# State-space outputs in two parts, table turns beside the taps, and two more raw weight places behind the tape

## The chip, the cores and the metric

One Trainium2 chip, all 8 cores. Each core runs the same program on its own inputs: the prompt shifted so that the core's 128 tokens come last, and one sequence of the sample group. The metric is the device time in microseconds of the slowest core. A core has TensorE (matmuls), VectorE, ScalarE, GpSimd (called POOL in the profile), SyncE (SP, which issues most transfers) and 16 DMA engines that all queues share. Each engine takes its instructions in the order in which the program gives them.

## What is computed

One decoder layer for 1024 prompt tokens and, for each of 8 sequences, 4 new tokens; 1024 features wide.

```python
h = rms_norm(x, norm_pre_mix);  proj = h @ w_in
xa, u, q, k, v, gates = jnp.split(proj, SPLITS, axis=-1)
ya = rglru_branch(xa, ...)      # width-4 convolution, two block-diagonal sigmoid gates, linear scan
yb = s5_branch(u, ...)          # complex diagonal state space, 32 groups x 64 states, then GELU and GLU
yc = dilated_window_attention(q, k, v, k_past, v_past)   # 12 heads, three (window, dilation) groups
merged = g0 * (ya @ w_proj_a) + g1 * (yb @ w_proj_b) + g2 * (yc @ w_proj_c)
x = x + rms_norm(merged @ w_out, norm_post_mix)
ff = jnp.square(relu(rms_norm(x, norm_pre_mlp) @ mlp_w1)) @ mlp_w2
x = x + rms_norm(ff, norm_post_mlp)
```

The outputs are x of both groups, the new states of the convolution, the scan and the state space, and the new keys and values.

## The kernel before

**Stages.** Weights come as a stream of tiles of 128 output features (512 KB each). The first 22 are the *tape*: u (4 tiles), xa (6), k and v (12), computed for all 1028 tokens; SP stores each scaled result to memory. Then come the *own products*, only for the core's own 132 tokens: q (6), gates (24), GLU, the three projections, out and the two MLP products. A tape product multiplies two halves of weight and input (`w_hi`, `w_lo`, made by ScalarE and VectorE from the raw weight). The first `EARLY` = 8 own products, numbers 0 to 7, use the raw weight itself, so its place is busy until the product is done; from number 8 on weights are split again.

**The order of work** is written out by hand in the list `PROG`, which every engine walks. A tape tile has four parts of two k-tiles each; one part is a *tick*, so tile n has ticks 4n to 4n + 3, and tick 88 is own product 0. Side work is put behind a tick with `_at`, or behind an own product with `_late` and, for ticks from 88 on, `AFTER_TAPE`.

**The state space** (ticks 31 to 59) runs in six chunks of 3, 3, 3, 3, 2 and 2 pairs of groups. For each: `turn` transposes the input table into PSUM banks 6 and 7, and ScalarE copies it out (`wtt`, line 882); `taps` makes the short convolution's kernel in the same banks, ScalarE copies it to `kpad` (line 889), and SP spreads it into the Toeplitz tiles `toep` with eight transfers; `states` multiplies u (`uch`, loaded by SP) with the turned table (line 1697), VectorE reads banks 6 and 7 (released at line 1339) and scans; `out` multiplies `toep` and `uch` (line 1712), then the states and the output table (line 1716), and ScalarE applies the GELU (`yg`, line 894). With chunk c's states at tick t = 34 + 4c, its turn is at t - 3, its taps at t - 2 and its output at t + 5, in front of the turn of chunk c + 2. VectorE's part of chunk c ends with the tables of chunk c + 2.

**The recurrence** (LRU) takes six row tiles: `conv` (VectorE, line 1007 and 1010), `gate_r` and `gate_i` (TensorE lines 1727 and 1736, ScalarE lines 796 to 798, 904, 913 and 914), `gated` (VectorE 1367, 1369), `root` (ScalarE 918, 919, with a table load), `scan` (VectorE 1377, 1382). It begins at `s5_end` (tick 60); gate_r of tiles 0 to 5 is at 4, 9, 14, 20, 27 and 30 ticks behind it, and conv n + 1 at the same tick as gate_r n.

**Around the tape's end.** At part 3 of the last tile SP stores tiles 20 and 21; a store waits for `scaled`, VectorE's scaling of that tile (lines 1276 and 1278), which for the last tile stands at own product 0. Raw weights live in four places of `w_raw`; SP asks for tile n + 3 at tape tile n, so that tiles 22, 23 and 24 are in place at the tape's end, and `weights_due` asks for the rest. POOL's `tape_end` (behind own product 1) loads the new keys and values, pair 1 of the heads into `stage` and some tables. Its `lru_end` (behind product 5) waits for the last scan and loads pair 0 into `kv0`, whose place the LRU used. `far_k` (line 704) of pair 0 stands behind product 7, the first attention scores (line 1810) behind product 9. `h_parts` splits the own input for products 8 and up, on ScalarE (803, 804) and VectorE (1409). POOL loads the sample group's cache in seven steps, one at `s5_end` and one at each `root`.

```python
                elif name == "tile" and item[2] == 3:
                    if n:
                        store(n - 1)
                    if n == T_U:
                        u_ready()
                    if n == NTAPE - 1:
                        store(n)
```

Of the kernel before, what the change touches and what calls it, by code (L numbers as in the profile page):

```python
# [111 lines left out]
RAW, RAW_S, RAW_H, RAW_E = 4, 1, 5, 5  # L112
# [6 lines left out]
MIDDLE_RAW = [*range(RAW), *range(RAW + RAW_S + RAW_H, RAW + RAW_S + RAW_H + RAW_E), RAW]  # L119


def raw_slot(i):
    if i < I_GLU:
        return i % RAW
    return (i - I_OUT) % (RAW + RAW_S + RAW_H) if i >= I_OUT else MIDDLE_RAW[(i - I_GLU) % len(MIDDLE_RAW)]

# [61 lines left out]
S5_TICK, S5_STEP = 34, 4  # L188
for _c in range(S5_N):
    _t = S5_TICK + S5_STEP * _c  # L190
    _at(_t - 3, "turn", _c)
    _at(_t - 2, "taps", _c)
    _at(_t, "states", _c)
    _at(_t + S5_STEP + 1, "out", _c)
_at(_t - 2, "decay", 0)
_t += S5_STEP + 2
# [29 lines left out]
_late(EARLY - 3, "lru_end", "h_parts")  # L226
# [53 lines left out]
def hybrid_layer(nc, t):  # L280
    v, s, pe, gp = nc.vector, nc.scalar, nc.tensor, nc.gpsimd
    with ExitStack() as ctx:
# [130 lines left out]
        lb = [lb0, at("S", "lb1", [P, NL], off=LB1_AT)]  # L413
        tail_hi = at("S", "tail_hi", [P, KD, P], F32R, 80256)
        kv = [kv0[:], stage[:, :, 0:T]]
# [27 lines left out]
        def raw(i):  # L443

            x = raw_slot(i)
            if x >= RAW + RAW_S + RAW_H:
                return raw_e[:, x - RAW - RAW_S - RAW_H]
            return w_raw[:, x] if x < RAW else raw_s[:, x - RAW] if x < RAW + RAW_S else raw_h[:, x - RAW - RAW_S]
# [8 lines left out]
        def flat(x):  # L457
# [5 lines left out]
        w_in = sems("w_in", RAW + RAW_S + RAW_H + RAW_E)  # L463
# [11 lines left out]
        s5_wt, s5_rx, s5_turned, s5_wtt, s5_taps, s5_kpad, s5_v, s5_v_read, s5_us, s5_st, s5_out, s5_y = (  # L475
            sem("s5_" + x) for x in ("wt", "rx", "turned", "wtt", "taps", "kpad", "v", "v_read", "us", "st", "out", "y"))
# [59 lines left out]
        def _(sy):  # L536
# [21 lines left out]
            def u_load(c):  # L558
                j0, nj = S5_JS[c]
                wait(sy, s5_out, c - 1)  # L560
                for tau in range(L):
                    sy.dma_start(uch[tau * GC:(tau + 1) * GC, c % 2, 0:2 * nj, 1:C + 1],
                                 t["u_d"][:, tau * C:(tau + 1) * C].rearrange("(g c) k -> c g k", c=GC)[:, 2 * j0:2 * (j0 + nj)]
                                 ).then_inc(ug_in[c % 2], 16)
# [27 lines left out]
            asked = NTAPE + RAW - 2  # L592
# [7 lines left out]
            for item in PROG:  # L600
                name, n = item[:2]
                if name == "tile" and item[2] == 0:
                    weight(n + RAW - 1)
# [7 lines left out]
                elif name == "taps":  # L611
                    sy.wait_ge(s5_kpad, n + 1)
                    wait(sy, s5_out, n - 1)
                    for tau in range(L):
                        off = (L - 1 - tau) * GC
                        nj = S5_JS[n][1]
                        sy.dma_start(toep[tau * GC:(tau + 1) * GC, n % 2, 0:2 * nj], kpad[:, 0:2 * nj, off:off + P]).then_inc(toep_in[n % 2], 16)
                elif name == "out" and n + 2 < S5_N:
                    u_load(n + 2)
                elif name == "own" and LAST_TILE[n] < I_GLU:  # L620
                    weights_due(LAST_TILE[n])
                elif name == "pv":
                    if n > 1:

                        sy.wait_ge(sa_pv, 1)
                        for x in range(n - 2, RAW_E if n == HP - 1 else n - 1):
                            weight(I_GLU + RAW + x)
                elif name == "late_loads":
                    sy.wait_ge(lru_h, T_XA)
                    sy.dma_start(t["ya"], ya[:]).then_inc(ya_out, 16)  # L630

                    sy.wait_ge(low_made["h"], len(K_PAIRS))
                    sy.wait_ge(whole_made["h"], len(K_PAIRS))
                    sy.wait_ge(own_mm, EARLY)
                    sy.dma_start(x_own[:], t["x"][:, :, F0:N]).then_inc(x_own_in, 16)
                    for i in range(I_GLU + RAW + RAW_E, NSTREAM):
                        if i == I_GLU + RAW + RAW_E:

                            sy.wait_ge(at_pv, HP)
                        if i == I_OUT + RAW + RAW_S:  # L640

                            sy.wait_ge(merged_n, 2 * KD)
                        weight(i)
# [9 lines left out]
        def _(pool):  # L653
# [54 lines left out]
            for item in PROG:  # L708
# [14 lines left out]
                elif name == "root":  # L723
                    if n + 2 < T_XA:
                        lru_load(n + 2)
                    cache_load(n + 1)
                elif name == "tape_end":
# [4 lines left out]
                    pair_load(1)  # L732
# [4 lines left out]
                elif name == "lru_end":  # L737
# [3 lines left out]
                    pair_load(0)  # L741
# [258 lines left out]
        def _(dve):  # L1000
# [312 lines left out]
            def s5_prepare(c):  # L1313

                j0, nj = S5_JS[c]
                wait(dve, s5_out, c - 1)
# [292 lines left out]
        def _(te):  # L1609
# [92 lines left out]
            def outputs(c):  # L1702
                j0, nj = S5_JS[c]
                te.wait_ge(toep_in[c % 2], 16 * L * (c // 2 + 1))
                te.wait_ge(s5_st, c + 1)
# [3 lines left out]
                out = [[ps[:, 6 + a, OC * j:OC * (j + 1)] for a in range(2)] for j in range(nj)]  # L1709
                for j in range(nj):  # L1710
                    for a in range(2):
                        pe.matmul(out[j][a], toep[:, c % 2, 2 * j + a], uch[:, c % 2, 2 * j + a, own_chunks], start=(j == 0), stop=False)
# [214 lines left out]
            SIDE_STEPS = {"turn": turn, "taps": taps, "states": states, "out": outputs, "scores": att_scores, "vT": att_values,  # L1927
# [160 lines left out]
```

## Time and profile before

| | us |
|---|---|
| median of 3 runs (range) | 692.08 (691.57 to 693.62) |
| the profiled execution | 691.41 |
| its span on the slowest core, core 2 | 689.3 |
| TensorE busy | 606.6 (88%) |
| VectorE busy | 485.7 (70%) |
| ScalarE busy | 295.4 (43%) |
| POOL busy | 42.5 (6%) |

The profile shows one execution, on the slowest core, in us from its first instruction. "Busy" is the time in which an engine has an instruction in work; a busy TensorE need not run at its full clock, which is why the granted clock stands beside it (1.00 is 2.4 GHz, 0.50 is 1.2 GHz). "Idle before" is charged to what ended the wait. The six cores not named below span 676.1 to 686.5 us; the slowest sets the time.

### The profile page before, as it was taken

What the parts mean: (1) busy time and instruction counts of PE and PEld (TensorE: products, weight loads), DVE (VectorE), ACT (ScalarE), POOL (GpSimd) and SP (SyncE); (2) the same over time, 40 slices, a digit from 0 to 9 for tenths busy, and PEclk for the clock granted to TensorE, in tenths of its full rate; (3) what the DMA queues carried; (4) which work ended last, traced back from release to release, by engine and by line L of the source; (5) the groups of instructions that cost most, each with busy time, mean ns of one, the idle gap of its engine ahead of it and who ended that gap; (6) DMA issues with size and microseconds to landing.
All of it is one profiled execution on the core that took longest, in us unless ns stands there. A gap on an engine that the chain in (4) does not pass through costs nothing.

```text
span 689.3 us, 12198 instructions; the slowest of 8 cores (676.1 to 689.3 us)
## 1 busy us (share of the span) xinstructions
PE 606.6 (88%) x4846; PEld 553.6 (80%) x4846; DVE 485.7 (70%) x1021; ACT 295.4 (43%) x504; POOL 42.5 (6%) x64
## 2 busy tenths in 40 slices
PE   2799999969999999999967369999999679887995
PEld 2699999869899998898946237679999678776995
DVE  2889999898878637677874815445625569999883
ACT  4730101111111203866667525436513566776771
POOL 0000000000000011222103021120000000000000
PEclk9999999987898999999987669999999999998998
DMA  8706274423332445545449552633894969889940
GB/s 230 256 22 138 58 147 115 86 54 70 92 72 86 112 129 172 146 133 135 122 140 315 176 207 94 212 125 128 270 288 152 313 252 334 254 285 292 290 164 32
DMA packets 47352, 115.45 MB, mean 167 GB/s; under 512 B 10896, under 2 KB 20432, under 8 KB 47296
## 3 DMA queue, kind: packets, MB, share of 16 engines
q1 hardware_dynamic: 42816, 98.55, 47.1%
q0 software_dynamic: 4480, 16.12, 8.0%
q8 instruction: 39, 0.64, 0.4%
q14 instruction: 17, 0.14, 0.1%
HBM read 99.72 MB, written 12.84 MB: 163 GB/s over the span
## 4 chain that ended last, share of the span: by engine, by line
PE 56%; DVE 23%; issue 8%; ACT 6%; DMA 6%; SPq 1%; POOL 0%; DVEq 0%; ACTq 0%; POOLq 0%
PE ps L1626 22%; PE ps L1792 8%; PE ps L1768 7%; PE ps L1797 4%; DVE xc L1010 3%; DMA x_raw<-in_x 2%; PE ps L1853 2%; DVE xc L1382 2%; PE ps L1897 2%; DVE sums L1428 2%; PE ps L1716 1%; DVE ext_lo L1102 1%; DMA raw_h<-in_w 1%; PE ps L1876 1%; DVE hid_hl L1409 1%
## 5 line engine op out<-in xcount | busy, mean ns | idle before, releaser
L1626 PE MATMUL ps<-xg_hi,w_hi 128*128 128x344 f32 x528 | 119.8, 336 | 18.3 <-DVE w_lo L1102 12.9
L1626 PE MATMUL ps<-xg_lo,w_hi 128*128 128x344 f32 x528 | 115.7, 329 | 0.0
L1626 PE MATMUL ps<-xg_hi,w_lo 128*128 128x344 f32 x528 | 114.9, 327 | 0.0
L1626 PEld LDWEIGHTS ps<-xg_hi,w_hi 128*128 128x128 f32 x528 | 90.6, 197 | 27.7 <-DVE w_lo L1102 13.2
L1626 PEld LDWEIGHTS ps<-xg_lo,w_hi 128*128 128x128 f32 x528 | 92.3, 196 | 0.0
L1626 PEld LDWEIGHTS ps<-xg_hi,w_lo 128*128 128x128 f32 x528 | 91.8, 195 | 0.0
L757 ACT ACTIVATE w_hi<-w_raw 128x1024 fp32r<-128x1024 f32 x45 | 47.2, 1051 | 68.1 <-PE ps L1626 67.6
L1428 DVE TENSOR_REDUCE sums<-ps 128x132 f32<-128x264 f32 x64 | 27.5, 429 | 30.2 <-PE ps L1797 29.9
L1792 PE MATMUL ps<-h_hl,w_hi 128*128 128x264 f32 x200 | 31.3, 300 | 7.7 <-DVE w L1102 7.7
L1102 DVE TENSOR_TENSOR w_lo<-w_raw,w_hi 128x1024 fp32r<-128x1024 f32 x22 | 26.8, 1220 | 11.5 <-ACT w_hi L757 11.5
L894 ACT ACTIVATE yg<-ps 128x102 f32<-128x102 f32 (+1 forms) x6 | 1.5, 249 | 76.9 <-PE ps L1716 76.9
L1102 DVE TENSOR_TENSOR w<-w_raw,w_hi 128x1024 bf16<-128x1024 f32 x23 | 28.2, 1231 | 8.6 <-ACT w_hi L757 8.5
L1792 PEld LDWEIGHTS ps<-h_hl,w_hi 128*128 128x128 f32 x200 | 26.5, 194 | 9.4 <-issue 9.3
L1792 PE MATMUL ps<-hid_hl,ext_hi 128*128 128x264 f32 x176 | 28.3, 306 | 0.3 <-issue 0.2
L1102 DVE TENSOR_TENSOR ext_lo<-raw_h,ext_hi 128x1024 bf16<-128x1024 f32 x21 | 25.2, 1218 | 2.4 <-ACT ext_hi L757 2.4
L1102 DVE TENSOR_TENSOR ext_lo<-w_raw,ext_hi 128x1024 bf16<-128x1024 f32 x18 | 21.9, 1220 | 6.8 <-ACT ext_hi L757 6.8
L1768 PEld LDWEIGHTS ps<-h_own,w_raw 128*128 128x128 f32 x128 | 17.1, 214 | 10.8 <-issue 10.8
L1792 PE MATMUL ps<-h_hl,ext_hi 128*128 128x264 f32 x144 | 21.8, 293 | 4.1 <-DVE ext_lo L1102 4.1
L1792 PEld LDWEIGHTS ps<-hid_hl,ext_hi 128*128 128x128 f32 x176 | 24.2, 201 | 0.6 <-DVE ext_lo L1102 0.3
L757 ACT ACTIVATE ext_hi<-raw_h 128x1024 fp32r<-128x1024 f32 x21 | 21.9, 1052 | 4.8 <-PE ps L1797 2.4
L1768 PE MATMUL ps<-h_own,w_raw 128*128 128x132 f32 x128 | 18.1, 306 | 6.5 <-DMA w_raw<-in_w 6.5
L1010 DVE SCALAR_TENSOR_TENSOR xc<-lx,lru_par,xc 128x1031 f32<-128x1031 f32 x18 | 23.3, 1294 | 0.6
(338 smaller groups left out, 1172.3 us busy)
## 6 DMA issues: line engine op xcount, KB each, us to landing
w_raw<-in_w SPq DMA_DIRECT2D x86, 512.0 KB, 5.6
raw_h<-in_w SPq DMA_DIRECT2D x35, 512.0 KB, 5.9
out_keep<-stage SPq DMA_DIRECT2D x18, 514.0 KB, 5.5
x_raw<-in_x SPq DMA_DIRECT2D x8, 514.0 KB, 11.0
raw_s<-in_w SPq DMA_DIRECT2D x7, 512.0 KB, 6.2
lx<-out_keep POOLq DMA_DIRECT2D x6, 512.0 KB, 4.4
stage<-out_keep POOLq DMA_DIRECT2D x6, 512.0 KB, 5.6
kv<-out_keep POOLq DMA_DIRECT2D x6, 512.0 KB, 4.3
```

The source lines that it names most:

```text
L757: s.activation(flat(parts_of(i)[0])[:, 0:cols], raw(i)[:, 0:cols], ACT.Copy).then_inc(w_half, 1)
L1010: step(v.scalar_tensor_tensor(out=out, in0=a, scalar=x, in1=b, op0=op, op1=op2))
L1102: v.tensor_tensor(lo, raw(i)[:, 0:cols], hi.bitcast(F32), ALU.subtract).then_inc(low_weight, 1)
L1382: step(v.tensor_tensor_scan(out=x[:], data0=a[:], data1=b[:], initial=0.0, op0=ALU.mult, op1=ALU.add))
L1409: v.tensor_tensor(to, source, hi.bitcast(F32), ALU.subtract).then_inc(low_made[name], 1)
L1428: v.tensor_reduce(sums[:, e % SUMS], got, AXIS.X, ALU.add).then_inc(own_sum, 1)
L1626: mm = pe.matmul(set_piece(b, q), w[:, b, k], x[:, k, piece], start=(k == 0 and part == 0), stop=(k == KD - 1 and part == 2))
L1768: mm = pe.matmul(ps[:, BANK[e], 0:M], w[:, w0 + k], WHOLE[kind][:, k], start=(k == 0), stop=(k == kts - 1))
L1792: pe.matmul(ps[:, BANK[e], 0:2 * M], w_h[:, w0 + k], hl[:, KD * x + k].rearrange("p a n -> p (a n)"), start=(x == 0 and k == 0), stop=False)
L1797: mm = pe.matmul(ps[:, BANK[e], 0:M], w_l[:, w0 + k], whole[:, KD * x + k], start=False, stop=(x == len(parts) - 1 and k == kts - 1))
L1853: mm = pe.matmul(out[:, cols], vn[0:k, 4 * c + x, rows], pt[0:k, a, P * (2 + c) + RQ * x:P * (2 + c) + RQ * x + RQ], start=False, stop=(c ...
L1897: mm = pe.matmul(ps[0:HQ, 6 + half, 0:AW // 2], pts[0:m, j], vc[:, j, cols] if j < KT else vnew[:, half], start=(j == 0), stop=(j == KT))
```

## The change

1. **Places in order.** The states of chunk 1 move from tick 38 to 39, and those of all later chunks by one tick too. Turn and taps of a chunk both stand one tick ahead of its states. The output is cut in two: `toeplitz` (the own part, line 1712's matmuls) one tick behind the next chunk's states, and `out` (the state part) one tick behind that. A new semaphore `s5_toep` lets SP's loads of `uch` and `toep` and VectorE's `s5_prepare` go on after the first part. The last output is at tick 61, so `s5_end` and the whole LRU stand one tick later; gate_r 4 and conv 5 pass from tick 87 to 88, behind own product 0.
2. **Raw places.** Two more (`raw_x`), for tiles 22 and 23, in memory that the state space's results held. SP asks for tiles 24, 25 and 26 at tape tiles 19, 20 and 21, and for tiles 22 and 23 at gate_r 4, after waiting for the stores of y and the states.
3. **Behind the tape.** Pairs 0 and 1 of the keys and values change places (0 into `stage` at `tape_end`, 1 into `kv0` at `lru_end`); `h_parts` moves from behind product 5 to behind product 2; the cache's loads are issued two steps at each of the first three roots.

```diff
-RAW, RAW_S, RAW_H, RAW_E = 4, 1, 5, 5
+RAW, RAW_S, RAW_H, RAW_E, RAW_X = 4, 1, 5, 5, 2
...
-MIDDLE_RAW = [*range(RAW), *range(RAW + RAW_S + RAW_H, RAW + RAW_S + RAW_H + RAW_E), RAW]
+MIDDLE_RAW = [*((x - RAW_X) % RAW for x in range(RAW)), *range(RAW + RAW_S + RAW_H, RAW + RAW_S + RAW_H + RAW_E), RAW]
...
 def raw_slot(i):
+    if i < NTAPE:
+        return i % RAW
+    if i < NTAPE + RAW_X:
+        return RAW + RAW_S + RAW_H + RAW_E + i - NTAPE
     if i < I_GLU:
-        return i % RAW
+        return (i - RAW_X) % RAW
...
-S5_TICK, S5_STEP = 34, 4
-for _c in range(S5_N):
-    _t = S5_TICK + S5_STEP * _c
-    _at(_t - 3, "turn", _c)
-    _at(_t - 2, "taps", _c)
+S5_TICKS = (34, 39, 43, 47, 51, 55)
+for _c, _t in enumerate(S5_TICKS):
+    _at(_t - 1, "turn", _c)
+    _at(_t - 1, "taps", _c)
     _at(_t, "states", _c)
-    _at(_t + S5_STEP + 1, "out", _c)
-_at(_t - 2, "decay", 0)
-_t += S5_STEP + 2
+    _next = S5_TICKS[_c + 1] if _c + 1 < S5_N else _t + 4
+    _at(_next + 1, "toeplitz", _c)
+    _at(_next + 2, "out", _c)
+_at(S5_TICKS[-1] - 2, "decay", 0)
+_t = S5_TICKS[-1] + 4 + 2
...
-_late(EARLY - 3, "lru_end", "h_parts")
+_late(2, "h_parts")
+_late(EARLY - 3, "lru_end")
...
+        raw_x = at("S", "raw_x", [P, RAW_X, KD * P], off=SIZE["S"] - 4 * RAW_X * KD * P)
...
-        kv = [kv0[:], stage[:, :, 0:T]]
+        kv = [stage[:, :, 0:T], kv0[:]]
...
-                wait(sy, s5_out, c - 1)
+                wait(sy, s5_toep, c - 1)
...
-            asked = NTAPE + RAW - 2
+            asked = NTAPE + RAW_X + RAW - 2
...
-                    weight(n + RAW - 1)
+                    weight(n + RAW - 1 + (RAW_X if n + RAW > NTAPE else 0))
...
-                elif name == "out" and n + 2 < S5_N:
+                elif name == "toeplitz" and n + 2 < S5_N:
                     u_load(n + 2)
+                elif name == "gate_r" and n == L // 2:
+
+                    sy.wait_ge(y_out, 16 * L)
+                    sy.wait_ge(st_out, 32)
+                    for x in range(RAW_X):
+                        weight(NTAPE + x)
...
-                    cache_load(n + 1)
+                    if n < T_XA // 2:
+                        cache_load(2 * n + 1)
+                        cache_load(2 * n + 2)
...
-                    pair_load(1)
+                    pair_load(0)
...
-                    pair_load(0)
+                    pair_load(1)
...
-                wait(dve, s5_out, c - 1)
+                wait(dve, s5_toep, c - 1)
...
-            def outputs(c):
+            def output_places(c):
+                return [[ps[:, 6 + a, OC * j:OC * (j + 1)] for a in range(2)] for j in range(S5_JS[c][1])]
+
+            def outputs_own(c):
+
                 j0, nj = S5_JS[c]
                 te.wait_ge(toep_in[c % 2], 16 * L * (c // 2 + 1))
-                te.wait_ge(s5_st, c + 1)
                 for bank in (6, 7):
                     free(bank)
...
-                        pe.matmul(out[j][a], toep[:, c % 2, 2 * j + a], uch[:, c % 2, 2 * j + a, own_chunks], start=(j == 0), stop=False)
+                        mm = pe.matmul(out[j][a], toep[:, c % 2, 2 * j + a], uch[:, c % 2, 2 * j + a, own_chunks], start=(j == 0), stop=False)
+                mm.then_inc(s5_toep, 1)
+
+            def outputs_state(c):
+                j0, nj = S5_JS[c]
+                te.wait_ge(s5_st, c + 1)
+                out = output_places(c)
                 for j in range(nj):
```

## Rows read from the trace of the kernel before

**Rows 1.** Busy PE, PEld, DVE, ACT, POOL by stretch; clock, DMA share, GB/s.
```profile
112.00:262.00 150.00, 141.82 (x1148) 135.28 (x1148) 111.44 (x247) 23.60 (x40) 5.74 (x10) 0.90 0.38 95
...
345.00:406.00 61.00, 34.43 (x241) 27.27 (x240) 36.98 (x63) 34.37 (x62) 11.95 (x16) 0.73 0.64 209
```

**Rows 2.** Span and mean granted TensorE clock of two cores.
```profile
core 0: 688.2 us, clock 0.946
...
core 2: 689.3 us, clock 0.937
```

**Rows 3.** Waits of TensorE, 112 to 262 us: total, times, longest.
```profile
PE ps L1712 <- DVEq L1339: 6.2, 3, 5.5
PE ps L1666 <- ACT yg L894: 1.8, 4, 0.5
```

**Rows 4.** Waits of TensorE, 345 to 406 us.
```profile
PE ps L1810 <- POOL far_k L704: 11.2, 1, 11.2
PE ps L1768 <- DMA w_raw<-in_w: 6.5, 2, 4.3
PE ps L1792 <- DVE w L1102: 6.3, 2, 5.2
```

**Rows 5.** Chain of waits: start, length, what; six whole tape tiles.
```profile
50.21 68.06 PE ps L1626 x432
```

**Rows 6.** Timeline of TensorE around the outputs: start, length, instruction [idle before].
```profile
153.31 2.71 PE L1712 MATMUL ps<-uch,toep 128*128 128x17 f32 x12 [5.46 <-DVEq L1339]
155.95 2.75 PE L1716 MATMUL ps<-st,rx 64*128 64x17 f32 x24
...
199.82 1.52 PE L1716 MATMUL ps<-st,rx 64*128 64x17 f32 x24
```

**Rows 7.** Busy time of two short stretches, columns as in group 1.
```profile
202.00:208.00 6.00, 6.00 (x49) 5.54 (x48) 5.29 (x15) 1.96 (x4) 0.00 (x0) 0.72 0.52 131
...
360.00:363.00 3.00, 0.00 (x0) 0.00 (x0) 0.00 (x0) 2.95 (x5) 1.22 (x2) 0.50 0.99 276
```

**Rows 8.** Timeline of VectorE, a tape weight's low half.
```profile
148.22 1.22 DVE L1102 TENSOR_TENSOR w_lo<-w_raw,w_hi 128x1024 fp32r<-128x1024 f32 x1
```

**Rows 9.** Groups of ScalarE, 112 to 262 us: busy, mean ns, idle before.
```profile
L882 ACT ACTIVATE wtt<-ps 128x768 f32<-128x768 f32 (+1 forms) x6 | 4.5, 742 | 26.5 <-PE ps L1666 26.5
```

**Rows 10.** Timeline of TensorE from the tape's end to the first scores.
```profile
345.41 0.50 PE L1736 MATMUL ps<-xc,lru_w 128*128 128x7 f32 x4
...
363.55 5.28 PE L1768 MATMUL ps<-h_own,w_raw 128*128 128x132 f32 x32 [4.29 <-DMA w_raw<-in_w]
...
401.67 1.22 PE L1810 MATMUL ps<-kv,q_sb 64*128 64x256 f32 x4 [11.18 <-POOL far_k L704]
```

**Rows 11.** Timeline of VectorE at the tape's end.
```profile
350.75 3.95 DVE L1010 SCALAR_TENSOR_TENSOR xc<-lx,lru_par,xc 128x1031 f32<-128x1031 f32 x3
...
355.71 0.50 DVE L1278 TENSOR_TENSOR stage<-ps,rstd 128x340 f32<-128x340 f32 x1
```

**Rows 12.** Waits of SP's own queue, 325 to 385 us.
```profile
SPq L550 <- DVE stage L1278: 32.4, 2, 18.2
```

**Rows 13.** Chain of waits from 340 to 406 us.
```profile
356.62 6.80 DMA w_raw<-in_w
...
390.92 2.32 DVE xc L1382
...
394.45 5.10 DMA kv<-out_keep
```

**Rows 14.** Groups of ScalarE, 345 to 406 us.
```profile
L798 ACT ACTIVATE lx<-ps,lru_half 64x512 f32<-64x512 f32 x4 | 2.7, 683 | 0.1
...
L919 ACT ACT_TABLE_LOAD x2 | 2.6, 1283 | 0.0
...
L913 ACT ACTIVATE lb<-la,lru_k 128x1031 f32<-128x1031 f32 x2 | 2.5, 1246 | 0.1
...
L803 ACT ACTIVATE h_hl<-h_own 128x264 fp32r<-128x264 f32 x4 | 1.6, 407 | 0.0
```

More of the change, by code:

```diff
@@ L445, in raw @@
             x = raw_slot(i)
+            if x >= RAW + RAW_S + RAW_H + RAW_E:
+                return raw_x[:, x - RAW - RAW_S - RAW_H - RAW_E]
             if x >= RAW + RAW_S + RAW_H:
@@ L460, in hybrid_layer @@
         ps = ctx.enter_context(nc.psum_tensor("ps", [P, 8, 512], F32))
-        w_in = sems("w_in", RAW + RAW_S + RAW_H + RAW_E)
+        w_in = sems("w_in", RAW + RAW_S + RAW_H + RAW_E + RAW_X)
         w_half, w_used = sem("w_half"), sem("w_used")
@@ L474, in hybrid_layer @@
         us_zero, us_in, ug_in, toep_in = sem("us_zero"), sem("us_in"), sems("ug_in", 2), sems("toep_in", 2)
-        s5_wt, s5_rx, s5_turned, s5_wtt, s5_taps, s5_kpad, s5_v, s5_v_read, s5_us, s5_st, s5_out, s5_y = (
-            sem("s5_" + x) for x in ("wt", "rx", "turned", "wtt", "taps", "kpad", "v", "v_read", "us", "st", "out", "y"))
+        s5_wt, s5_rx, s5_turned, s5_wtt, s5_taps, s5_kpad, s5_v, s5_v_read, s5_us, s5_st, s5_toep, s5_out, s5_y = (
+            sem("s5_" + x) for x in ("wt", "rx", "turned", "wtt", "taps", "kpad", "v", "v_read", "us", "st", "toep", "out", "y"))
         y_out, st_out, z_in = sem("y_out"), sem("st_out"), sem("z_in")
@@ L612, in _ @@
                     sy.wait_ge(s5_kpad, n + 1)
-                    wait(sy, s5_out, n - 1)
+                    wait(sy, s5_toep, n - 1)
                     for tau in range(L):
@@ L1708, in outputs @@
                 own_chunks = slice(C + 2 - OC, C + 2)
-                out = [[ps[:, 6 + a, OC * j:OC * (j + 1)] for a in range(2)] for j in range(nj)]
+                out = output_places(c)
                 for j in range(nj):
                     for a in range(2):
-                        pe.matmul(out[j][a], toep[:, c % 2, 2 * j + a], uch[:, c % 2, 2 * j + a, own_chunks], start=(j == 0), stop=False)
+                        mm = pe.matmul(out[j][a], toep[:, c % 2, 2 * j + a], uch[:, c % 2, 2 * j + a, own_chunks], start=(j == 0), stop=False)
[3 more added lines that the diff above has]
+                te.wait_ge(s5_st, c + 1)
+                out = output_places(c)
                 for j in range(nj):
@@ L1925, in total @@
                 mm.then_inc(done, 1)
-            SIDE_STEPS = {"turn": turn, "taps": taps, "states": states, "out": outputs, "scores": att_scores, "vT": att_values,
+            SIDE_STEPS = {"turn": turn, "taps": taps, "states": states, "toeplitz": outputs_own, "out": outputs_state, "scores": att_scores, "vT": att_values,
                           "pT": att_turn, "pv": att_out}
```

1 line of the change is left out of this document (added).

## Prediction

> **What bounds the kernel now.** I read the table by stage first, then the waits of TensorE in the two stages that the change touches, then timelines, and last the chain of waits. All times are core 2's, the slowest [rows 2]. TensorE is busy almost throughout the tape and attention, so a stage is worth what TensorE idles in it and what a low clock costs it. Two stages stand out [rows 1]: the state-space stage (112 to 262 us), busy for 141.8 of 150 us but at a mean clock of 0.90, and the stage behind the tape (345 to 406), busy for only 34.4 of 61 us at 0.73. In the first, the reader is to see 6.2 us of waits for line 1339 (the read of banks 6 and 7), 5.5 of them at once, and 1.8 for the GELU [rows 3]. In the second: 11.2 us for the first `far_k`, 6.5 for raw weights, 6.3 for split weights [rows 4].
>
> **State-space stage, work that stays.** A quarter tile takes 68.06/24 = 2.84 us at full clock [rows 5]. Thirty of them lie between the first turn (118.1) and tick 61, 85 us; the small matmuls add some 34 us at full clock (24 output matmuls 1.52 [rows 6]). Before, this took until 258.4, 140.3 us, so with 8.2 us of waits about 12.5 us is the price of half clock: the 24 output matmuls of chunk 0, soon after the wait of 5.46, took 2.75 [rows 6].
>
> **Splitting the outputs.** No matmul is added. Both halves of an output came right behind each other and in front of the next turn, some 4 us of narrow work, and the clock fell beside three such groups (one is in [rows 7]) as well as after the long wait. Now they are 2.84 us apart. I take the falls as gone: 12.5 us gained. The bounds are 0 (every group still falls) and 12.5; I take the upper end because groups of 2 us (the last two outputs) had none.
>
> **The second chunk later.** VectorE's `w_lo` of tile 10 stands behind the states and tables of chunk 0 and starts at 148.22 [rows 8]. One tick later TensorE comes to the read of banks 6 and 7 with 2.84 us of tile 10 in between, but tile 10 itself now waits for that `w_lo`. VectorE is 1.0 us later too, by the first new gap: `w_lo` ends at 150.5, tile 10's first quarter runs to 153.4, the read comes at 154.1. Left of the 5.5 us are 0.9 + 0.9; later chunks add about 1.6 in the same two places. Gain about 8.2 - 3.4 = 4.8, the GELU waits (a tick away now) included.
>
> **Turn beside taps.** The taps write the banks that the turn wrote, so they now wait for ScalarE's copy `wtt`: 0.74 us on average [rows 9] plus hand-over, about 0.9. Six of them are 5.4 us of new idle time; behind TensorE everything waits. From 0 (copy hidden, which program order excludes) to 1.3 each (ScalarE in a weight copy); I take 0.9. What comes free is a tick between turn and taps, hidden work. The net: 12.5 + 4.8 - 5.4 = 11.9, less about one for short hand-overs and less the 0.5 by which the first LRU gate waits: **10.3 us earlier at the end of the tape**, 335.1 instead of 345.4 [rows 10]. SP's Toeplitz loads, state loads (now after the Toeplitz half) and stores move by a tick and land a tile ahead of their readers: nothing.
>
> The Trainium skill, page "TensorE: Matmul & The Clock Gate", section "A second HAM failure mode: psum-queue depth-cycling", says that frequent short idles between groups of matmuls make the clock swing. That speaks against the six new gaps; the trace shows falls beside narrow groups with waits of 0.45 us in them. By that rule the clock's 12.5 us would not all come back (the second rival).
>
> **LRU one tick later.** Gates, scans and convolutions all move by 2.84 us against the tape. The fifth row tile's first gate (`gate_r` 4) passes from tick 87 to own product 0, behind its matmuls, on the in-order TensorE. On VectorE the last tape tile's scaling now precedes convolution 5 (0.8 + 3.95 us [rows 11]) but follows scan 3, itself 2.84 later, and another tile's scaling (1.4) has slipped before gated 3. Before it ended 10.8 us after the tape (at 356.2 [rows 11]); now 10.8 - 5.0 + 2.8 + 1.4 = 10.0 after: at 345.
>
> **The two new raw places.** Own products 0 and 1 now read tiles 22 and 23, which SP issues at `gate_r` 4. In SP's queue that item stands behind both last stores, and the stores wait for the scalings, 18.2 us at the longest [rows 12]. So where tiles 22 to 24 used to be in place when the tape ended, and product 0 began 1.5 us after it, product 0 now waits for: scaling (345), store, tile 27, then tile 22. In the trace the first weight behind the store landed 6.80 us after its issue [rows 13], 7.2 after the store's. Tile 22 is one transfer further back: 0.52 MB at 276 GB/s [rows 7] is 1.9 us. It lands at 345 + 9 = **about 354: TensorE idles 19 us behind the tape**. Bounds of that landing: 7.2 us (no cost for the place in the queue) and 10.8; I take 9.
>
> **From there to the attention.** Before: product 3 started at 363.55, the last scan ended near 393.5 [rows 10, 13], then the pair's load (5.1), `far_k` and the scores at 401.67. Now, with durations of ScalarE's groups [rows 14] and of VectorE's passes over 1031 columns (1.2): product 0 at half clock 2.6 and gate_r 4 1.9 (358.4); products 1 and 2 and gate_i 4 (363.3); ScalarE's second gate 2.1 and two passes 2.5 (367.9); `h_parts`, moved ahead, 2.5 and a copy (370.7); gate_r 5 2.4, gated 4 beside it (373.1); root 3.4 (376.5); copies, table, gate_i 5 and two passes 6.6 (383.1); weight 30 high, then low on VectorE, gated 5, 4.6 (387.7); root 3.4 (391.1); weight 31 high and low, one sum, and weight 32's halves behind a gate copy with its table, 4.9 (396.0); scan 5.8 (**401.8**). That is 8.3 us later than before, although the tape ended 10.3 earlier.
> What comes back: pair 0 goes to `stage`, loaded at `tape_end`, so its 5.1 us are no longer behind the LRU's end [rows 13]. But `far_k` stands in POOL's queue behind `lru_end`, which waits for the last scan, and behind three DMA issues: 401.8 + 0.2 + 1.6 + 1.8 + 0.2 = 405.6. `h_parts` early and cache loads early (seven pairs within three roots) end no wait of TensorE [rows 4]: nothing; DMA load in the LRU stage rises, with its buffers a tile ahead. Scores start at 405.6 against 401.67: **4 us later**. From there TensorE is busy and nothing changes.
>
> **The other cores.** Core 0 spans 688.2 against 689.3 [rows 2] but lost less clock in the first stage, so it gains about 3.5 less there; it would end near 690.5, still below core 2's 693.3.
>
> **The sum.** The profiled execution took 691.41 us with a span of 689.3. -10.3 (tape) + 18.6 (LRU end against the tape's) - 4.3 (pair load) = +4.0: 695.4. The median of the runs is 0.7 above that execution: **696 us**.
>
> **Rivals.**
> 1. Faster: the load is early after all. If the last tile's scaling follows the tape's end directly (1.5 us, not 10), tiles 22 and 23 land 8.5 us earlier and so does the LRU's end, and the 10.3 us of the first stage hold: 687.5. It decides from a scaling that ends 4 us or less after the tape (half the gain: 692). For it: the scaling itself takes 1.3 us. Against it: scan 3 stands before it in VectorE's order, and the scaling before it ended at 10.8. Chance 0.2.
> 2. The clock does not come back: each of the five or six turn-and-taps groups with its 0.9 us gap makes it fall as the mildest output group did: a mean clock of 0.72 over 202 to 208 us [rows 7] is 6 x 0.28 = 1.7 us lost. Five of them are +8: 704. For it: narrow matmuls and a gap in 2.7 us. Against: turns and taps had no fall beside them alone. Chance 0.15. The Trainium skill's rule above would give this case.
> 3. Even: tile 22 lands like the first weight (7.2), and `h_parts` hides in the wait for product 0's successors (2.5 us off the LRU's chain): -4.3, 691.7. This is also the case in which the two parts do what they say and one pays the other. Chance 0.15.
>
> The forecast has 0.5. About 0.3% (2.1 us) is what a measurement can tell from no change: 690.0 to 694.2 is "same". Slower (0.6) is 0.45 of the forecast's 0.5 and rival 2; same (0.2) is rival 3 and the forecast's low edge; faster (0.2) is rival 1. The range, 687.5 to 703, reaches rival 1's time and almost rival 2's.
>
> **What would show it.** Right: tape ends 8 to 11 us earlier; no wait for line 1339 above 1 us; six waits of about 0.9 us of the taps for `wtt`; a mean clock above 0.95 in the first stage; one wait of 15 us or more of the first own product for its raw weight, the largest of TensorE; no long wait of `far_k` for a pair; last scan 65 us or more after the tape. Wrong: the first raw weight there within 12 us, a scan 5 that ends before 397, or a clock of 0.90 or less again between taps and states. If other cores than 2 set the time, the sum shifts by up to 3 us.

## The result and the profile after

The changed kernel takes **705.34 us** (median of 4 runs, 704.98 to 706.72) against 691.91 us beside it: a ratio of 1.0193, 95% interval 1.0171 to 1.0214. It is slower, as forecast, but by 13.4 us and not by 4, and above the forecast's range. The profiled execution took 705.45 us, its span is 703.4 us, and its slowest core is core 1. Taken again on another occasion, the same kernel had 702.96 us (below), so some 2.4 us of the result belong to the occasion (the hour or the chip).

Span and clock of three cores, as in [rows 2]. Core 2, the slowest before, is now the fastest; core 1 is the slowest, 2.5 us above core 3 (700.9):

```profile
core 0: 697.1 us, clock 0.937
core 1: 703.4 us, clock 0.936
core 2: 692.2 us, clock 0.943
```

Both stages on core 1, columns as in [rows 1]. The first has its full clock back (0.90 before, on core 2). The second is no better than before:

```profile
112.00:262.00 150.00, 140.22 (x1213) 131.98 (x1212) 119.14 (x257) 25.55 (x41) 6.18 (x10) 1.00 0.39 102
345.00:411.00 66.00, 33.83 (x229) 27.60 (x230) 34.29 (x56) 32.50 (x57) 8.82 (x13) 0.71 0.51 153
```

Waits of TensorE from 112 to 262 us, answering to [rows 3] (total, times, longest). Line 1697 is the taps, 1644 the tape, 1357 VectorE's read of banks 6 and 7, 1763 a gate's tails (its last seven columns, which go into a bank of the tape):

```profile
PE ps L1697 <- ACT wtt L900: 5.5, 6, 1.0
PE ps L1644 <- DVE w_lo L1120: 1.8, 2, 1.2
PE ps L1733 <- DVEq L1357: 1.4, 3, 0.6
PE ps L1763 <- DVE stage L1296: 1.1, 1, 1.1
```

The six waits for `wtt` are there with 5.5 us (forecast 5.4), and the one wait of 5.5 us is gone. From 262 to 342 us there is one wait, which had no counterpart before:

```profile
PE ps L1644 <- ACT lx L922: 4.1, 1, 4.1
```

It costs more than its length. In this wait the granted clock fell to 0.50 (1.2 GHz), and the tape's next quarter took 5.2 us instead of 2.84. TensorE on core 2 of the same kernel taken again:

```profile
299.95 1.20 PE L1644 MATMUL ps<-xg_hi,w_hi 128*128 128x344 f32 x3 [4.13 <-ACT lx L922]
...
304.38 0.96 PE L1644 MATMUL ps<-xg_hi,w_lo 128*128 128x344 f32 x3
305.17 0.63 PE L1644 MATMUL ps<-xg_hi,w_hi 128*128 128x344 f32 x3
```

Half clock here lasts 3.4 or 6.8 us on each of the eight cores. The kernel before, e4 and e13, which have neither the later ticks nor this wait, have none on any core between 292 and 312 us.

From 342 to 409 us, answering to [rows 4]. Line 1795 is the own products with whole weights, 1819 those with split ones, 1837 the scores:

```profile
PE ps L1795 <- DMA raw_x<-in_w: 15.4, 1, 15.4
PE ps L1819 <- DVE w L1120: 10.4, 2, 5.5
PE ps L1837 <- POOL far_k L720: 7.8, 1, 7.8
PE ps L1754 <- ACT la L816: 2.7, 1, 2.7
```

SP's timeline shows where the 15.4 us come from (start, length, instruction). It waits for 13.26 us in the last two stores; only then do weight 27 and the two for `raw_x` go out:

```profile
336.38 13.26 SPq L560 DMA_DIRECT2D out_keep<-stage  x2
349.68 0.43 SPq L553 DMA_DIRECT2D w_raw<-in_w  x1
350.21 1.23 SPq L553 DMA_DIRECT2D raw_x<-in_w  x2
```

And the chain of waits of core 1, which begins at that transfer and ends at the first scores:

```profile
350.21 5.97 DMA raw_x<-in_w
356.31 3.86 PE ps L1795 x16
...
401.62 2.32 DVE xc L1400
404.62 1.06 POOL kv L695 x2
...
406.30 1.81 POOL far_k L720
408.36 1.23 PE ps L1837 x4
```

The transfer takes 5.97 us, product 0 begins at 356.3, the last scan at 401.6 (forecast of its end 401.8; it ends near 404), and the scores at 408.4, against 401.67 on core 2 [rows 10].

To compare kernels without hanging on one core, I use the median over the eight cores of the profiled execution for four numbers: the tape's end (start of product 0 less its wait), the start of product 0, the start of the first scores, and what is left from there to the end. Where gate_r 4 stands at tick 87 (before, e4, e7 to e14 and e16), the first column holds its 1.5 us too.

| kernel | time, ratio to before (95%) | tape ends | product 0 | scores | rest |
|---|---|---|---|---|---|
| before | 692.1 | 343.1 | 343.1 | 398.5 | 284.7 |
| changed | 705.34, 1.0193 (1.0171-1.0214) | 338.9 | 356.1 | 408.5 | 290.0 |
| e1 changed, again | 702.96, 1.0148 (1.0118-1.0179) | 340.0 | 357.1 | 409.5 | 288.9 |
| e2 weights early | 693.39, 1.0017 (0.9998-1.0037) | 339.7 | 340.1 | 399.4 | 289.1 |
| e3 state space only | 695.46, 1.0049 (1.0029-1.0069) | 339.1 | 339.1 | 404.6 | 286.0 |
| e4 behind the tape only | 701.78, 1.0130 (1.0098-1.0163) | 343.7 | 358.9 | 406.6 | 288.7 |
| e7 e2, gate_r 4 in the tape | 687.02 lowest | 340.0 | 340.0 | 389.4 | 294.2 |
| e8 four edits | 683.75 lowest | 340.1 | 340.1 | 390.0 | 291.0 |
| **e9 best** | **679.90, 0.9804 (0.9756-0.9851)** | 339.1 | 339.3 | 388.0 | 285.5 |
| e10 e9, outputs joined | 680.70, 0.9811 (0.9774-0.9848) | 339.8 | 339.8 | 388.4 | 285.4 |
| e11 e3, gate_r 4 in the tape | 694.63, 1.0017 (0.9997-1.0036) | 341.5 | 341.5 | 404.2 | 286.1 |
| e12 changed, gate_r 4 in the tape | 699.05, 1.0092 (1.0058-1.0125) | 341.1 | 356.4 | 407.1 | 288.2 |
| e13 e9, state space of before | 683.91, 0.9881 (0.9840-0.9923) | 344.6 | 344.9 | 392.8 | 286.1 |
| e14 e9, ring at place 0 | 682.39, 0.9860 (0.9826-0.9893) | 338.5 | 338.5 | 388.6 | 288.8 |
| e15 changed, gated earlier | 699.84, 1.0112 (1.0076-1.0149) | 337.2 | 353.3 | 405.7 | 288.3 |
| e16 e9, `h_parts` late | 681.93, 0.9847 (0.9805-0.9888) | 338.8 | 338.8 | 389.3 | 285.6 |

The runs e5 to e8 fell on an occasion when some cores held a lower clock (the kernel before had a median of 714.02 us there and a lowest of 689.65), so for e7 and e8 the table gives the lowest time. The steps of e5 and e7 come again in e9 to e14. e1 to e4, e5 to e8 and e9 to e16 ran on three different chips, and the kernel before had 692.73, 714.02, and 693.59 (e9 to e12) or 691.97 us (e13 to e16) beside them, so small steps are read from the columns on the right.

### The profile page after: what moved, and what is told of

The parts are those of the page before. It is cut to its first block, busy times and chain, and to the rows that moved or that the text cites. A ratio compares the mean times of both kernels' runs of the same rounds, so it can differ in the third digit from the quotient of the medians.

```text
span 703.4 us, 12193 instructions; the slowest of 8 cores (692.2 to 703.4 us)
## 1 busy us (share of the span) xinstructions
PE 606.2 (86%) x4846; PEld 553.6 (79%) x4846; DVE 485.8 (69%) x1021; ACT 295.8 (42%) x504; POOL 42.8 (6%) x64
## 4 chain that ended last, share of the span: by engine, by line
PE 54%; DVE 22%; ACT 8%; issue 7%; DMA 5%; SPq 2%; POOL 1%; DVEq 0%; ACTq 0%; POOLq 0%
PE ps L1644 21%; PE ps L1819 8%; PE ps L1795 8%; PE ps L1824 4%; DMA x_raw<-in_x 2%; PE ps L1880 2%; DVE xc L1028 2%; DMA raw_h<-in_w 2%; PE ps L1924 2%; DVE sums L1446 1%; DVE ext_lo L1120 1%; PE ps L1903 1%; DVE xc L1400 1%; DVE hid_hl L1427 1%; ACT L937 1%
## 5 line engine op out<-in xcount | busy, mean ns | idle before, releaser
L1644 PEld LDWEIGHTS ps<-xg_hi,w_hi 128*128 128x128 f32 x528 | 88.9, 194 | 34.0 <-DVE w_lo L1120 15.2
L1644 PE MATMUL ps<-xg_lo,w_hi 128*128 128x344 f32 x528 | 113.8, 325 | 0.0
L1644 PEld LDWEIGHTS ps<-xg_lo,w_hi 128*128 128x128 f32 x528 | 90.7, 193 | 0.0
L775 ACT ACTIVATE ext_hi<-w_raw 128x1024 fp32r<-128x1024 f32 x18 | 18.9, 1052 | 12.8 <-DMA w_raw<-in_w 7.3
L685 POOL DMA_DIRECT2D lx<-out_keep x6 | 3.5, 586 | 319.3 <-DVEq L1523 248.7
```

The lines of the kernel that those rows point to most:

```text
L775: s.activation(flat(parts_of(i)[0])[:, 0:cols], raw(i)[:, 0:cols], ACT.Copy).then_inc(w_half, 1)
L1644: mm = pe.matmul(set_piece(b, q), w[:, b, k], x[:, k, piece], start=(k == 0 and part == 0), stop=(k == KD - 1 and part == 2))
```

## The experiments

**e1, the changed kernel unaltered**, to see what belongs to the occasion.

> The changed kernel once more, unaltered, to see whether the granted clock of 0.81 that all cores show near 508 to 544 and 584 to 598 us belongs to it. Theory A (the schedule itself brings it): 0.81 again for 15 us or more on every core, 705 +- 2 us. Theory B (it came with the hour or the chip): little or none of it, and 696 +- 2 us, the blind forecast.

702.96 us: the time lies between the two theories, the clock is theory B's. In this profile no core is at 0.81 at any time; in the first one each core stood there for 18 to 45 us (last section). Without that the miss is 7 us, and it has other causes.

**e2, tiles 22 and 23 asked for ahead of the last two stores.**

```diff
                 elif name == "tile" and item[2] == 3:
+                    if n == NTAPE - 1:
+                        sy.wait_ge(y_out, 16 * L)
+                        sy.wait_ge(st_out, 32)
+                        for x in range(RAW_X):
+                            weight(NTAPE + x)
                     if n:
                         store(n - 1)
...
-                elif name == "gate_r" and n == L // 2:
```

> The changed kernel, with tiles 22 and 23 asked for ahead of the last two stores instead of at gate_r 4. Theory 1 (the loads stand in SP's queue behind the store that waits for the last scaling): TensorE's wait of 15.4 us before own product 0 goes below 3 us, gate_r 4 and the last scan come 8 to 12 us earlier, and the time falls by 7 to 12 us against the changed kernel. Rival: the LRU's chain on ScalarE and VectorE, not the load, ends the stage; the wait goes but turns up before the first attention scores, and the time falls by less than 3 us.

693.39 us, 9.6 less than e1. Product 0 starts 17 us earlier, but the scores only 10. The timeline of TensorE on core 1 shows what is late next:

```profile
340.10 2.04 PE L1794 MATMUL ps<-h_own,raw_x 128*128 128x132 f32 x16 [0.59 <-DMA raw_x<-in_w]
...
348.03 0.99 PE L1762 MATMUL ps<-xc,lru_w 128*128 128x7 f32 x4 [5.89 <-DVE stage L1295]
...
399.64 1.23 PE L1836 MATMUL ps<-stage,q_sb 64*128 64x256 f32 x4 [7.76 <-POOL far_k L719]
```

The gate's matmul behind product 0 is gate_r 4's. It waits 5.9 us for VectorE's scaling of the last tape tile, because it writes a bank that this tile holds. In the changed kernel this wait lay hidden behind the one for the weight. So the place in SP's queue costs 10 us at the scores, and a second cost of the change stands just behind it.

**e3, the state-space changes alone; e4, the rest alone.**

> The kernel before with the state-space part of the change alone: outputs in two parts, turn beside taps, second chunk a tick later, hence the LRU a tick later; raw places, pairs, h_parts and cache loads as before. Theory 1: state-space stage without half clock, 10 us earlier at its end; 4 us lost again where the tape waits for ScalarE to read gate_r 2's tails, and some more behind the tape because gate_r 4 is behind own product 0: 687 to 691 us. Rival (what the stage gains, a lower clock later takes back): 0.81 clock in the projections and 692 us or more.

> The kernel before with the rest of the change alone: two raw places, pairs 0 and 1 exchanged, h_parts and cache loads early; the state space, and so the LRU's ticks, as before (Toeplitz and state halves right behind each other). Theory 1: own product 0 waits 15 us or more for its raw weight, the pair's load no longer stands behind the last scan; 694 to 700 us, slower than before. Rival: the early pair pays for it, 692 us or less.

Neither came out as expected. e3 ends its tape 4 us earlier than before (1.5 of them because gate_r 4 no longer stands there) and starts the scores 6 us later: 695.46 us. With the ticks one later, gate_r 4 is behind the tape here too and waits 6.72 us for the scaling (core 1). e4 has the tape's end of before, the wait for the weight (14.9 us on core 1) and a longer rest (288.7 against 284.7): 701.78 us, above the upper end of what I expected. Something behind the scores costs 4 us as well.

**e5, the ring of weight places; e6, gate_r 2 earlier**, both on e2. Four weight places turn by two in the changed kernel. The out and MLP products still begin at place 0, which now comes free two products later. e5 lets them begin where a place is free first:

```diff
+LATE_RAW = [*((x - RAW_X) % RAW for x in range(RAW)), *range(RAW, RAW + RAW_S + RAW_H)]
...
-    return (i - I_OUT) % (RAW + RAW_S + RAW_H) if i >= I_OUT else ...
+    return LATE_RAW[(i - I_OUT) % len(LATE_RAW)] if i >= I_OUT else ...
```

> This is e2_early (tiles 22 and 23 asked for ahead of the last two stores, 693.39 us) with one more edit: the ring of raw weight places of the out and MLP products begins at the place that comes free first. In the trace of e2_early and e1_again the first two out products wait 2.4 us (put down to issue) and 2.2 us (for the raw weight), 4.6 together; in the kernel before they wait 0.6. Theory (the two rotated places make the first out weights be asked for two products late): both waits fall to about 0.6, 3 to 4 us less from the first scores to the end, 689.5 to 691. Rival (the first split weight and the sum of squares behind them set the time anyway): under 1 us less, 692.5 to 693.5.

> This is e2_early (693.39 us) with gate_r 2 one tick earlier (tick 74 instead of 75), so that its tails are not written into bank 5 in the quarter tile just ahead of the tile that needs that bank. Theory (the wait of 4.1 us of the tape for ScalarE's read of the tails, which the prediction did not have, moves everything behind it): the wait is gone, the tape ends 4 us earlier, and at least 3 us of it reach the end: 689.5 to 690.5. Rival (the recurrence's own chain on VectorE and ScalarE sets the first scores, and it runs on during the wait): tape ends 4 us earlier, scores less than 1.5 us earlier, 692 to 693.5.

Their times say nothing (710.61 and 712.64 us beside 714.02). e5's cores without a lower clock have a rest of 282.5 to 288.4 us, e2's 286.3 to 291.4, which speaks for the ring. e6 tells its answer by its waits, here of core 7 from 262 to 345 us: the later tick of gate_r 2 alone does not make the wait of 4.1 us. With gate_r 2 a tick earlier the tape still waits:

```profile
PE ps L1644 <- ACT lx L922: 3.9, 1, 3.9
```

VectorE's timeline gives another reason. In the changed kernel, core 1:

```profile
290.25 0.88 DVE L1294 TENSOR_TENSOR stage<-ps,rstd 128x688 f32<-128x688 f32 x1 [0.22 <-DVE xc L1028]
291.04 0.50 DVE L1296 TENSOR_TENSOR stage<-ps,rstd 128x340 f32<-128x340 f32 x1
291.46 1.22 DVE L1120 TENSOR_TENSOR w_lo<-w_raw,w_hi 128x1024 fp32r<-128x1024 f32 x1
292.60 1.23 DVE L1385 SCALAR_TENSOR_TENSOR xc<-lx,xc 128x1031 f32<-128x1031 f32 x1
293.74 1.23 DVE L1387 SCALAR_TENSOR_TENSOR la<-la,lb 128x1031 f32<-128x1031 f32 x1
```

and in the kernel before, core 2:

```profile
297.74 1.23 DVE L1367 SCALAR_TENSOR_TENSOR xc<-lx,xc 128x1031 f32<-128x1031 f32 x1 [0.23 <-DVE xc L1010]
298.89 1.22 DVE L1369 SCALAR_TENSOR_TENSOR la<-la,lb 128x1031 f32<-128x1031 f32 x1
300.03 0.86 DVE L1276 TENSOR_TENSOR stage<-ps,rstd 128x688 f32<-128x688 f32 x1
```

One tick later, `gated` 1 passed from tick 71 to 72, over a tile's edge, and now stands behind a scaling and a `w_lo`: 2.6 us. ScalarE's root 1 waits for it, ScalarE's read of gate_r 2 stands behind root 1, and tile 19 waits for that read.

**e7, gate_r 4 back at tick 87, on e2; e8, the edits of e2, e5, e6 and e7 together.**

```diff
-    _at(_t + _r, "gate_r", _m, (_t + _r) // 4)
+    _g = _t + _r - {4: 1}.get(_m, 0)
+    _at(_g, "gate_r", _m, _g // 4)
```

> This is e2_early (693.39 us) with gate_r 4 at tick 87, in the tape as before, instead of behind own product 0. Conv 5 stays at tick 88. Theory (the fifth row tile's chain begins about 4 us late behind product 0, at half clock, and all later root, scan and far_k steps follow): scores 3 to 4 us earlier, 689.5 to 690.5. Rival (VectorE, behind scan 3 and the last scaling, sets that chain): under 1 us, 692.5 to 693.5.

> The four edits together on the changed kernel: early tiles 22 and 23, ring begun at the free place, gate_r 2 and gate_r 4 one tick earlier. If the costs add (theory), 693.39 less 3.5 less 3.5 less 3 is 683.4 us, with 0.5 to 1 lost where they overlap: 683 to 686, clearly faster than the kernel before (692.7). Rival (one chain hides the others): 688 to 691.

In e7 the tape ends as in e2 and the scores start **10 us** earlier, more than either theory had: 389.4 against 399.4. On core 4, gate_r 4 runs at once, and what waits for the scaling is a later product, for 0.46 us:

```profile
337.68 0.50 PE L1763 MATMUL ps<-xc,lru_w 128*128 128x7 f32 x4
...
346.28 2.07 PE L1795 MATMUL ps<-h_own,w_raw 128*128 128x132 f32 x16 [0.46 <-DVE stage L1296]
```

The lowest times are 687.02 and 683.75 us, with all cores at 0.81 for some 110 us of the late stages. So, at the first scores and once the weights are early, one tick of one gate is worth as much as the weights' place in the queue.

**e9, the best version**: as e8, with gate_r 2 left alone, and `gated` and `root` of row tiles 1 and 3 at ticks 71 and 83, where they were before.

```diff
-    _at(_t + _r + _i + 1, "gated", _m)
-    _at(_t + _r + _i + 1, "root", _m)
+    _g = _t + _r + _i + (0 if _m in (1, 3) else 1)
+    _at(_g, "gated", _m)
+    _at(_g, "root", _m)
```

> The changed kernel with tiles 22 and 23 early, the ring begun at the free place, gate_r 4 back at tick 87, and gated and root of row tiles 1 and 3 one tick earlier (ticks 71 and 83, where the kernel before had them), so that on VectorE they stand ahead of the scaling and the split weight of the next tile instead of behind them. Theory: the wait of 3.9 to 4.1 us of tile 19 for ScalarE's read comes from these two (0.88 + 0.50 + 1.22 = 2.6 us ahead of gated 1), not from the place of gate_r 2; it falls to about 1.5 us, the tape ends 2.5 us earlier than in e8_all_four, and the fastest runs are at 681.5 to 683. Rival: the wait stays at 4 and the fastest runs stay at 683.7 to 685.

**679.90 us, 2.0% faster than the kernel before** and 3.3% faster than the changed one. The tape's wait falls to 2.7 us, by less than I had expected (1.5), so `gated` 1 explains 1.4 of the 4.1 us (core 4):

```profile
PE ps L1647 <- ACT lx L925: 2.7, 1, 2.7
```

The 2.7 us that are left stay open. gate_r 2 is still a tick later than before; its earlier tick together with that of `gated` 1 was tried only in e13, where all the ticks of the kernel before are back and this wait is gone.

**e10, both parts of each output at one tick again**, on e9.

```diff
-    _at(_next + 1, "toeplitz", _c)
+    _at(_next + 2, "toeplitz", _c)
```

> As e9_all_gated, but both parts of each state-space output at one tick again (the Toeplitz part moved one tick back, beside the state part). Theory (narrow matmuls in one piece of about 4 us let the clock fall, the split brought it back): half clock returns for stretches between 118 and 262 us, 3 to 9 us are lost to it there on most cores, and the tape ends that much later; 3 to 6 us slower than e9. Rival (the later places, away from the turns, were what brought the clock back, or the wait of 5.5 us that is gone): no half clock, within 1 us of e9.

The same time (680.70). From 118 to 262 us, core 3 of e10, where most clock was lost (columns as in [rows 1]), and then core 3 of e9:

```profile
118.00:262.00 144.00, 136.25 (x1167) 130.32 (x1165) 112.02 (x248) 25.62 (x41) 5.85 (x10) 0.96 0.42 97
```

```profile
118.00:262.00 144.00, 134.24 (x1173) 125.70 (x1172) 113.44 (x250) 25.84 (x43) 6.18 (x10) 1.00 0.43 100
```

The other seven cores of e10 have 0.99, all of e9 have 1.00. So the joined outputs do let the clock fall again, but for 1.7 us on seven cores, and 5.1 on one; the kernel before lost 8.5 to 15.4. With the outputs at their new places and the long wait gone, most of the clock is back without the cut in two. Which of these two brought it was not tried apart, nor what the cut alone would give at the old places.

**e11 and e12, gate_r 4 alone**, on e3 and on the changed kernel.

> As e3_state_space_only (state-space changes alone, 695.46 us), but with gate_r 4 at tick 87, in the tape. Conv 5 stays at tick 88. Theory (it is gate_r 4's step over the tape's end that turned the gain of the state-space stage into a loss): first scores 8 to 10 us earlier than in e3, at 393 to 397 us; 686 to 689 us, faster than the kernel before by 3 to 6 us. Rival (the scaling of the last tile, the convolution and the pair load behind the recurrence set it): under 3 us less than e3, 692.5 to 695.

> The changed kernel (702.96 us in e1_again) with gate_r 4 alone at tick 87; tiles 22 and 23 are still asked for behind the last two stores. Theory of the prediction (product 0 waits 17 us for its weight, and gate_i 4 stands behind products 1 and 2, so that an earlier gate_r 4 cannot help while the weight is late): 700 to 702.5 us, under 3 us less. Rival (the two costs add): the 6.4 us that the same step gave with early weights, 696 to 697.5 us.

e11 gains little over e3 (694.63 against 695.46; ratios 1.0017 and 1.0049, whose intervals touch): with gate_r 4 right, the raw weights are late. On core 1:

```profile
353.49 3.86 PE L1779 MATMUL ps<-h_own,w_raw 128*128 128x132 f32 x16 [7.02 <-DMA w_raw<-in_w]
```

They are asked for behind the stores, which wait for the scaling, as before; a tape that ends earlier only waits longer. With the two raw places, once they are filled in time, this wait is gone (the line at 346.28 in e7 above has 0.46 us). e12 gains 3.9 us over e1, between the two theories. The three limits (weights, gate_r 4, scaling) lie side by side. Taking away one shows the next.

**e13, the state space of before on e9's rest; e14, e9 without the ring.**

> The best version (e9_all_gated, 679.9 us) with the state-space stage and the recurrence's ticks of the kernel before: only the raw places (asked for early), the ring, and the changes behind the tape. Gates, gated and roots are at the ticks of the kernel before. Theory A (the state-space changes give about 4 us at the tape's end, the rest of e9's gain comes from the early weights and from the pair): 683 to 686 us. Theory B (as the prediction had it, the state-space changes give 10 us): 689 to 691 us. Theory C (they give nothing once the late stage is right): 680 to 681 us.

> e9_all_gated with the ring of the out and MLP products begun at place 0 again, as in the changed kernel. Theory (the raw places' rotation delays the first two out weights): the first scores start as in e9, the time from there to the end grows from 285.5 us (median of the cores) to about 289; 682.5 to 684 us. Rival: under 1 us more than e9, 680 to 681.

e13 has 683.91 us: beside the rest of e9 the state-space changes are worth **4.0 us** (5.3 by the ratios to before, whose intervals just overlap), theory A. Its tape ends 5.5 us later than e9's. e14 confirms the ring: the scores start nearly as in e9 (388.6 and 388.0), and the rest is 3.3 us longer (2.5 in the time), at the first out product. Core 1 of e14:

```profile
526.01 5.50 PE L1796 MATMUL ps<-merged,w_raw 128*128 128x132 f32 x32 [4.06 <-issue]
```

and core 1 of e9:

```profile
521.66 1.96 PE L1798 MATMUL ps<-merged,w_raw 128*128 128x132 f32 x16
524.41 2.04 PE L1798 MATMUL ps<-merged,w_raw 128*128 128x132 f32 x16 [0.78 <-DMA w_raw<-in_w]
```

**e15, `gated` and `root` alone on the changed kernel; e16, e9 with `h_parts` behind product 5.**

> The changed kernel (702.96 us) with gated and root of row tiles 1 and 3 alone one tick earlier. Theory: the wait for ScalarE's read of the tails falls from 4.1 to 2.7 us as in e9 against e8, the last scaling ends earlier with it, and the whole ends 1 to 2 us earlier: 701 to 702. Rival (the wait is hidden behind the 17 us for tile 22): no change, 702.5 to 703.5.

> e9_all_gated with the split of the own input back behind product 5. The prediction charged 2.5 us to its early place on ScalarE, ahead of the recurrence's fifth root. Theory: on the chain of the recurrence, so that the first scores start 1 to 2.5 us earlier, 677.5 to 679. Rival (its first reader, product 8, would wait for it instead): same or slower, 680 to 682.

e15: 699.84 us, 3.1 less than e1 and more than I expected. It acts twice: the tape ends 2.8 us earlier, and `gated` 3 ahead of a scaling lets VectorE come to the last scaling sooner, so SP waits for less time in the stores (core 4, where e1 and the first profile have 13.26 us too):

```profile
334.81 9.79 SPq L561 DMA_DIRECT2D out_keep<-stage  x2
```

e16: 681.93 us, not faster than e9; the scores start 1.3 us later, and the wait of the first split product is 7.9 us on core 4 against 6.4 in e9. The early split of the own input costs nothing in e9: the 2.5 us that I had charged to it are not on the path there. In the changed kernel itself, with late weights, this was not tried.

## Why the prediction missed

The sign was right, the size was not. The forecast had core 2 at 693.3. Against it, core 1 of the changed kernel (703.4) and core 2 of e1 (699.2):

| step | forecast | changed, core 1 | e1, core 2 |
|---|---|---|---|
| tape ends | 335.1 | 340.9 (+5.8) | 340.4 (+5.3) |
| wait for tile 22 | 18.9 | 15.4 (-3.5) | 17.3 (-1.6) |
| product 0 to scores | 51.6 | 52.1 (+0.5) | 52.7 (+1.1) |
| scores to end | 287.6 | 295.0 (+7.4) | 288.8 (+1.2) |
| sum of the misses | | +10.2 | +6.0 |

- **The state-space stage** came out nearly as worked out. The first gate stands at 260.4 on core 2 of e1; 268.2, less 10.3 and plus a tick, is 260.8. Half clock is gone, the second chunk's wait is 0.61 instead of 5.46, the waits left there and for `w_lo` come to 3.2 us (forecast 3.4), and the taps wait 5.5 us. The reason that I gave for the clock does not hold: by e10, at the new places, the split is worth 1.7 us on most cores, not 12.5.
- **"LRU one tick later" missed the wait of 4.1 us**, the first term that failed. With the half clock behind it (5.2 us instead of 2.84 for a quarter tile on core 2 of e1) it costs about 6.5 us, more than the whole miss at the tape's end. It was put at nothing. I had seen that a scaling slips ahead of `gated` 3, and priced it for the last scaling alone. The same happens at `gated` 1, where ScalarE's root and the next gate's read hang on it, and then the tape. e15 prices the two together at 3.1 us; 2.7 us of the wait, and half clock on seven of eight cores, stay.
- **The two raw places** did what the forecast said: issued behind both stores, they end as the longest wait of TensorE. The size was 15.1 to 18.4 us on the eight cores of the first profile, within 4 us of the forecast. The last scaling ended 8.4 us after the tape (forecast 10.0), and product 0 began 7.0 us later on core 1 and 8.9 on core 2 of e1 (forecast 9). So on core 1 the half of rival 3 that had the tile land like the first weight came true, and part of the miss at the tape's end was made good here. e2 shows the cause by taking it away: the wait is gone.
- **gate_r 4 behind product 0**: I had counted its 1.9 us of matmuls, and not that its bank is held by the last tile until the scaling. In the changed kernel the weight is later still, so the bank cost nothing there. e12 has 50.7 us from product 0 to the scores and e1 52.4, so its place costs 1.7 (counted: 1.9 of matmuls). But the bank decides what any repair is worth: 10 us at the scores in e7.
- **"From there TensorE is busy and nothing changes" was wrong**, the second failed term: the rotation of the places, which stands in the diff, delays the first out weights. e14 against e9: 3.3 us. The waits behind 406 us did not enter the forecast. Its 287.6 us for this stretch was core 2's, 2.9 above the median of the cores, which hid a part of it in e1.
- **"The other cores stay below core 2" was wrong.** Core 2 had lost 15.4 us of clock in the first stage, the others 8.5 to 10.2, so they gained 5 to 7 less. In e1 all eight cores lie between 695.7 and 701.2, and core 0, not core 2, sets the time: 2.0 us more.
- **The occasion**: 705.34 against 702.96 us. This carries the time past 703, the forecast's upper bound; the 7 us under it are the failed terms above.

Rival 1 (the load is early after all) fell: the last scaling ends at 349.3 on core 1, 8.4 us after the tape. Rival 2 (the clock stays low between turns and taps) fell: 1.00. The rule of the Trainium skill that stood beside it, page "TensorE: Matmul & The Clock Gate", section "A second HAM failure mode: psum-queue depth-cycling", says that frequent short idles between groups of matmuls make the clock swing. It isn't borne out by this stage: six gaps of up to 1.0 us beside narrow matmuls brought no fall. Rival 3 took `h_parts` as worth 2.5 us; e16 shows none beside e9.

## What to carry to other kernels

Moving a block of side work by one tick looks like a shift, but each item that crosses an edge (the end of a tile, the end of the tape) lands behind other work on its engine: list these items one by one, and ask for each what bank or buffer it then waits for. Here the stage gained 4 us, and with such crossings in place the first scores came 6 us later than before (e3). Where buffers are given out in a ring, follow the rotation to its last user. And where several waits end close together, undo them together before judging one: e11 alone would have thrown away a step that is worth 10 us at the first scores beside early weights. A wait can also cost more than its length, where the clock falls in it.

## What was not expected of the hardware

In the first profile of the changed kernel the granted clock stood at 0.81 for 18 to 45 us on every core, all behind the scores, neither of the two levels of 1.2 and 2.4 GHz. Core 1, three stretches (columns as in [rows 1]):

```profile
508.00:522.00 14.00, 13.55 (x100) 13.33 (x100) 3.05 (x10) 0.74 (x2) 0.00 (x0) 0.81 0.83 251
530.00:544.00 14.00, 14.00 (x106) 14.00 (x105) 5.92 (x23) 5.32 (x20) 0.00 (x0) 0.81 0.19 68
584.00:598.00 14.00, 14.00 (x129) 13.65 (x128) 13.72 (x29) 10.33 (x21) 0.00 (x0) 0.81 0.99 321
```

The first of them on core 1 of e1, the same program:

```profile
508.00:522.00 14.00, 13.50 (x117) 13.34 (x118) 3.40 (x11) 1.12 (x3) 0.00 (x0) 1.00 0.97 280
```

TensorE is as busy in both and the program is the same, so the schedule alone isn't the cause. From the scores to the end core 1 lost 21.2 us to a low clock in the first and 12.8 in e1, and its rest is 6.5 us longer (295.0 and 288.5). In e7 and e8 the same level held for 111 to 119 us on all cores. The cores held it in pairs: in the first profile cores 0 and 1 for 45.4 us each, 2 and 3 for 30.3, 4 and 5 for 22.2, 6 and 7 for 18.1. In e5, cores 2 and 3 had it for 116 and 114 us, 4 and 5 for 248 and 247, and the other four not at all. The Trainium skill, page "TensorE: Matmul & The Clock Gate", section "Seeing it yourself", has a limiter that takes a whole die to 13/16 (0.81) once three of its cores run dense matmuls. The level agrees. The whole die doesn't: in e5 cores 0 and 1 stayed free of it while 2 and 3 of the same die had it, so here it went by pairs. Nor does that condition alone explain when it comes: from 112 to 262 us the tape ran densely on all eight cores at 1.00 in the first profile. What set it off isn't settled here; the program isn't it alone, and the chips, which differ between the occasions, were not compared.
